# Splitting the last depthwise tile, its layer norm and half of the next product by token halves

**Profile.** The page is one execution under the profiler, slowest core; times in us unless marked ns, Lnnn a source line. Parts: engine busy times, 40 slices in busy tenths (PEclk is TensorE's granted clock), DMA queues, the critical chain, the costliest instruction groups (busy, mean ns, idle before and its releaser), DMA issues.

```text
span 1081.6 us, 14272 instructions
## 1 busy us (share of the span) xinstructions
PE 1061.5 (98%) x4935; PEld 885.0 (82%) x4935; DVE 702.7 (65%) x954; ACT 460.5 (43%) x687; POOL 121.9 (11%) x130
## 2 busy tenths in 40 slices
PE   9989989999999999999999999999999999999997
PEld 7777768988888888888888888898888888888885
DVE  7899886687676767623265676659776767652325
ACT  7999935344343434311134342334343434331111
POOL 2788820000000000000000020000000000000001
PEclk9999999999999999999999999999999999999999
DMA  9577414123232222432226222302332222242211
GB/s 346 140 190 157 116 39 156 40 78 108 86 102 92 100 94 97 158 115 98 97 98 214 92 103 98 116 21 89 106 99 95 97 97 97 97 156 98 98 39 78
DMA packets 34102, 118.87 MB, mean 110 GB/s; under 512 B 3728, under 2 KB 4752, under 8 KB 34064
## 3 DMA queue, kind: packets, MB, share of 16 engines
q1 hardware_dynamic: 29600, 102.10, 26.9%
q0 software_dynamic: 2448, 8.91, 4.3%
q10 hardware_dynamic: 2016, 7.34, 2.0%
HBM read 109.43 MB, written 2.10 MB: 103 GB/s over the span
## 4 chain that ended last, share of the span: by engine, by line
PE 88%; ACT 7%; DVE 2%; DMA 1%; issue 1%; SPq 1%; POOL 0%; DVEq 0%; POOLq 0%; ACTq 0%
PE ps L1033 17%; PE ps L1035 17%; PE ps L1034 17%; PE ps L1043 11%; PE ps L1045 11%; PE ps L1044 11%; ACT prods L514 2%; PE ps L1181 1%; ACT wh L455 1%; ACT diagh L494 1%; ACT diagl L495 1%; DMA raw<-d_weights 1%; ACT wl L457 1%; DVE ps L783 1%; SPq L349 0%
## 5 line engine op out<-in xcount | busy, mean ns | idle before, releaser
L1033 PE MATMUL ps<-xh,wh 128*128 128x512 f32 x816 | 317.8, 389 | 0.3 <-DVE wl L716 0.2
L1034 PE MATMUL ps<-xl,wh 128*128 128x512 f32 x816 | 317.5, 389 | 0.0
L1035 PE MATMUL ps<-xh,wl 128*128 128x512 f32 x816 | 317.5, 389 | 0.0
L716 DVE TENSOR_TENSOR wl<-raw,wh 128x1024 fp32r<-128x1024 f32 x71 | 87.1, 1230 | 164.6 <-ACT wh L455 162.9
L1033 PEld LDWEIGHTS ps<-xh,wh 128*128 128x128 f32 x816 | 153.2, 188 | 32.7 <-DVE wl L716 0.6
L1035 PEld LDWEIGHTS ps<-xh,wl 128*128 128x128 f32 x816 | 153.2, 188 | 32.1
L1034 PEld LDWEIGHTS ps<-xl,wh 128*128 128x128 f32 x816 | 153.2, 188 | 31.8
L455 ACT ACTIVATE wh<-raw 128x1024 fp32r<-128x1024 f32 x84 | 88.3, 1055 | 176.4 <-PE ps L1045 170.8
L1043 PE MATMUL ps<-wh,hh 128*128 128x512 f32 x352 | 137.1, 389 | 0.0
L1045 PE MATMUL ps<-wh,hl 128*128 128x512 f32 x352 | 136.9, 389 | 0.0
L1044 PE MATMUL ps<-wl,hh 128*128 128x512 f32 x352 | 136.9, 389 | 0.0
(11 more groups left out here) (137 smaller groups left out, 1484.6 us busy)
## 6 DMA issues: line engine op xcount, KB each, us to landing
raw<-d_weights SPq DMA_DIRECT2D x178, 512.0 KB, 3.3
wl<-raw POOLq DMA_DIRECT2D x13, 512.0 KB, 6.9
xraw<-d_x_fm SPq DMA_DIRECT2D x8, 256.0 KB, 5.4
res<-d_x_tm SPq DMA_DIRECT2D x4, 512.0 KB, 7.3
res<-d_rows POOLq DMA_DIRECT2D x4, 512.0 KB, 5.0
brow<-d_rows ACTq DMA_DIRECT2D x3, 512.0 KB, 3.9
grow<-d_rows ACTq DMA_DIRECT2D x3, 512.0 KB, 6.1
brow_n<-d_rows ACTq DMA_DIRECT2D x3, 512.0 KB, 7.8
```

Of the source, the lines that this page charges most:

```text
L716: eng.tensor_tensor(l, raw[:, u % RAW, :], h.bitcast(f32), ALU.subtract).then_inc(w_lo, 1)
L1033: eng.matmul(ps[:, bank, cols], a, xh[:, k, cols], start=(k == 0), stop=False)
L1034: eng.matmul(ps[:, bank, cols], a, xl[:, k, cols], start=False, stop=False)
L1035: mm = eng.matmul(ps[:, bank, cols], b, xh[:, k, cols], start=False, stop=(k == KD - 1))
```

**Old kernel.**

| what | value |
|---|---|
| median of 3 runs | 1083.2 us |
| span of the profiled execution | 1081.6 us |
| TensorE busy | 1061.5 us (98%) |
| VectorE busy | 702.7 us (65%) |
| ScalarE busy | 460.5 us (43%) |
| GpSimd busy | 121.9 us (11%) |
| first matmul of conv_out starts at | 155.43 us |

**Task.**

```python
def conformer_conv_module(x, w_in, b_in, w_dw, b_dw, ln_g, ln_b, w_out, b_out):
    h = x @ w_in + b_in
    a, gate = jnp.split(h, 2, axis=-1)
    h = a * jax.nn.sigmoid(gate)
    h = causal_depthwise_conv(h, w_dw, b_dw)        # width 31
    h = jax.nn.silu(layer_norm(h, ln_g, ln_b))
    return h @ w_out + b_out
...
        x = layer_norm(DEEPNORM_ALPHA * x + y, norm1_g[i], norm1_b[i])
```

**Change tried.** Tile 7 has 20 taps on TensorE (16 before), 11 on GpSimd (8 before) and none on VectorE (7 before), all in two halves of 256 tokens, in two banks of PSUM. Its sum, the transposes, the statistics, the root, the normalization and conv_out's first half go by halves of the tokens too. The first half's values are normalized by VectorE, the second half's by ScalarE. Both fillers there (32 and 12 transposes) are gone. The sigmoid of tile 7 stands two products earlier, VectorE's first statistics come behind the sum of tile 6, and weight unit 17 gets its low part by DMA like units 4 to 16. The residual is no longer multiplied ahead of time: GpSimd's DMA adds the output bias divided by alpha, from a row in SBUF, and the sum of the first norm multiplies by alpha. The diff is cut: declarations, `lo`, waits that only count one root more, and unchanged lines are left out.

```diff
-PE_TAPS = [5, 5, 5, 5, 5, 5, 5] + [16]
-GP_TAPS = [9, 9, 9, 9, 9, 9, 9] + [8]
+PE_TAPS = [5, 5, 5, 5, 5, 5, 5] + [20]
+GP_TAPS = [9, 9, 9, 9, 9, 9, 9] + [11]
...
-LAST_EARLY = [0, 1, 1, 1, 2, 4]
-BY_DMA = range(LEAD + 1, U_CONV_OUT + 1)
+LAST_EARLY = [0, 2, 3, 3, 3, 4]
+BY_DMA = range(LEAD + 1, U_CONV_OUT + 2)
+HCOLS = SEQ // 2
+HALVES = [slice(0, HCOLS), slice(HCOLS, SEQ)]
+HT = NT // 2
...
+        def add_last(h):
+            j = KD - 1
+            for i in range(1, GP_TAPS[j]):
+                if h == 0 and i == GP_TAPS[j] - 2:
+                    lo(BY_DMA[-1])
+                n = adds_before(j) + h * (GP_TAPS[j] - 1) + i - 1
+                eng.wait_ge(gp_prod, products_before(j) + h * GP_TAPS[j] + i + 1)
+                eng.wait_ge(gp_add, n)
+                eng.tensor_tensor(gsum[:, j % 2, HALVES[h]], gsum[:, j % 2, HALVES[h]], prods[:, n % PRODS, 0:HCOLS],
+                                  ALU.add).then_inc(gp_add, 1)
         add_products(0, range(1, AT_ONCE))
         lo(LEAD + 1)
         add_products(0, range(AT_ONCE, GP_TAPS[0]))
         for j in range(1, KD):
             for u in (2 * j + LEAD, 2 * j + 1 + LEAD):
-                if u in BY_DMA:
+                if u in BY_DMA and u < BY_DMA[-1]:
                     lo(u)
-            add_products(j, range(1, GP_TAPS[j]))
+            if j < KD - 1:
+                add_products(j, range(1, GP_TAPS[j]))
             if 1 <= j <= NT:
-                eng.wait_ge(res_mul, j)
-                eng.dma_start(res[:, j - 1, :], rows_d[R_BO1:R_BO1 + 1, :].partition_broadcast(P),
-                              accum_op=ALU.add).then_inc(res0_ok, 16)
-        mixer_root(0, 1, 0, NT)
+                if j == 1:
+                    eng.wait_ge(xtm_in, 16 * NT)
+                    eng.wait_ge(bo1_ok, 1)
+                eng.dma_start(res[:, j - 1, :], brow[:, :], accum_op=ALU.add).then_inc(res0_ok, 16)
+        add_last(0)
+        add_last(1)
+        for h in range(2):
+            mixer_root(h, h + 1, h * HT, HT)
         for n in range(2):
             for t in range(NT):
-                norm_root(1 + n * NT + t, n * NT + t + 1, t)
+                norm_root(ROOTS + n * NT + t, n * NT + t + 1, t)
...
+        def last_products(h, first, last):
+            j = KD - 1
+            for i in range(first, last):
+                k = DV_TAPS[j] + i
+                c = C_CDW_W + j * TAPS + k
+                if i == 0:
+                    eng.wait_ge(conv_c, j - 1)
+                    dst = gsum[:, j % 2, HALVES[h]]
+                else:
+                    n = adds_before(j) + h * (GP_TAPS[j] - 1) + i - 1
+                    eng.wait_ge(gp_add, n - PRODS + 1)
+                    dst = prods[:, n % PRODS, 0:HCOLS]
+                k += h * HCOLS
+                eng.activation(dst, glu[:, j % 2, k:k + HCOLS], ACT.Copy, scale=par[:, c:c + 1]).then_inc(gp_prod, 1)
...
-            if 1 <= j <= NT:
-                if j == 1:
-                    eng.wait_ge(xtm_in, 16 * NT)
-                eng.activation(res[:, j - 1, :], res[:, j - 1, :], ACT.Copy, scale=ALPHA).then_inc(res_mul, 1)
+            if j == 1:
+                eng.wait_ge(bo1_in, 16)
+                eng.activation(brow[:, :], brow[:, :], ACT.Copy, scale=1.0 / ALPHA).then_inc(bo1_ok, 1)
             if j < len(LAST_EARLY):
                 diagonals(KD - 1, range(last_at, last_at + LAST_EARLY[j]))
                 last_at += LAST_EARLY[j]
...
             for i in range(AT_ONCE, GP_TAPS[j]):
                 diagonals(j + 1, ahead[:2])
                 ahead = ahead[2:]
+                if j == KD - 2 and i == GP_TAPS[j] - 2:
+                    sigmoid(KD - 1)
                 products(j, i, i + 1)
             if ahead:
                 diagonals(j + 1, ahead)
-        his([U_CONV_OUT + 1, U_CONV_OUT + 2])
+        eng.wait_ge(glu_s, KD)
+        eng.wait_ge(dw_pe, KD - 2)
+        eng.activation(gluh[:, 1, PAD:CW], glu[:, 1, PAD:CW], ACT.Copy).then_inc(glu_hi, 1)
+        last_products(0, 0, AT_ONCE)
+        table_of(ACT.Silu)
+        ct_out(KD - 3)
+        last_products(0, AT_ONCE, AT_ONCE + 3)
+        his([U_CONV_OUT + 1])
+        last_products(0, AT_ONCE + 3, GP_TAPS[KD - 1])
+        last_products(1, 0, 3)
+        ct_out(KD - 2)
+        his([U_CONV_OUT + 2])
+        last_products(1, 3, 7)
+        his([U_CONV_OUT + 3])
+        last_products(1, 7, GP_TAPS[KD - 1])
+        eng.wait_ge(res0_ok, 16 * NT)
         row(brow[:, :], R_BO2, bo_in)
-        ct_out(KD - 2)
-        table_of(ACT.Silu)
-        eng.wait_ge(ct_stat, 1)
-        ct_out(KD - 1)
-        ahead = {2: U_CONV_OUT + 3, 3: U_CONV_OUT + 4, 5: U_CONV_OUT + 5, 7: U_CONV_OUT + 6}
-        for k in range(KD):
-            eng.wait_ge(zt, k + 1)
-            if k >= 2:
-                eng.wait_ge(x_lo, X0 + k - 1)
-            eng.activation(slb[:, k % 2, :], ps[:, 4 + k % 2, :], ACT.Silu, scale=par[:, C_CLN_G + k:C_CLN_G + k + 1],
+        last_ct_out(0)
+        ahead = {10: U_CONV_OUT + 4, 12: U_CONV_OUT + 5, 14: U_CONV_OUT + 6}
+        for i in range(2 * KD):
+            h, k = divmod(i, KD)
+            eng.wait_ge(zt, i + 1)
+            if i >= 2:
+                eng.wait_ge(x_lo, X0 + i - 1)
+            eng.activation(slb[:, i % 2, HALVES[h]], ps[:, FM[i % 2], 0:HCOLS], ACT.Silu, scale=par[:, C_CLN_G + k:C_CLN_G + k + 1],
                            bias=par[:, C_CLN_B + k:C_CLN_B + k + 1]).then_inc(sl, 1)
-            eng.wait_ge(sl, k + 1)
-            eng.activation(xh[:, k, :], slb[:, k % 2, :], ACT.Copy).then_inc(x_hi, 1)
-            if k in ahead:
-                his([ahead[k]])
+            eng.wait_ge(sl, i + 1)
+            eng.activation(xh[:, k, HALVES[h]], slb[:, i % 2, HALVES[h]], ACT.Copy).then_inc(x_hi, 1)
+            if i == 3:
+                last_ct_out(1)
+            if i == 4:
+                eng.wait_ge(rstd_ok, 2)
+                eng.wait_ge(nmr_ok, 1)
+                for t in range(HT, NT):
+                    eng.activation(ctm[:, t, :], ctm[:, t, :], ACT.Identity, scale=rstd[:, t:t + 1],
+                                   bias=nmr[:, t - HT:t - HT + 1]).then_inc(zc_b, 1)
+            if i in ahead:
+                his([ahead[i]])
...
+        def conv_half(h):
+            j = KD - 1
+            eng.wait_ge(gp_add, adds_before(j) + (h + 1) * (GP_TAPS[j] - 1))
+            eng.wait_ge(dw_pe, j + 1 + h)
+            eng.wait_ge(ct_pe, j - 1)
+            c = C_CDW_B + j
+            eng.scalar_tensor_tensor(out=cbuf[:, j % 2, HALVES[h]], in0=gsum[:, j % 2, HALVES[h]], scalar=par[:, c:c + 1],
+                                     in1=ps[:, LAST_BANK[h], HALVES[h]], op0=ALU.add, op1=ALU.add).then_inc(conv_c, 1)
+        def variance(h):
+            eng.wait_ge(ct_pe, KD + h)
+            for t in range(h * HT, (h + 1) * HT):
+                ins = eng.bn_stats(stats[:, t, 2, :], ps[:, CT, t * P:(t + 1) * P])
+            ins.then_inc(ct_stat, 1)
+            eng.wait_ge(ct_stat, h + 1)
+            eng.wait_ge(st_ok, seq[0])
+            for t in range(h * HT, (h + 1) * HT):
+                ins = eng.bn_aggr(mv[:, t, :], stats[:, t, :, :].rearrange("p a b -> p (a b)"))
+            ins.then_inc(var_ok, 1)
+        def normalized(part):
+            for t in range(HT):
+                c = ctm[:, t, ZC_PARTS[part] * P:ZC_PARTS[part + 1] * P]
+                eng.tensor_scalar(c, c, mv[:, t, 0:1], rstd[:, t:t + 1], ALU.subtract, ALU.mult).then_inc(zc, 1)
+        eng.wait_ge(ct_ok, 4)
+        stats_of(0, 0, 0, HALF)
+        conv_half(0)
+        stats_of(1, 0, 0, HALF)
+        eng.wait_ge(ct_ok, KD - 1)
+        stats_of(0, 1, HALF, D - P)
+        variance(0)
+        stats_of(1, 1, HALF, D - P)
         eng.wait_ge(var_ok, 1)
         eng.wait_ge(rstd_ok, 1)
-        eng.wait_ge(ct_ok, KD)
-        def normalized(part):
-            for t in range(NT):
-                c = ctm[:, t, ZC_PARTS[part] * P:ZC_PARTS[part + 1] * P]
-                eng.tensor_scalar(c, c, mv[:, t, 0:1], rstd[:, t:t + 1], ALU.subtract, ALU.mult).then_inc(zc, 1)
         for part in range(3):
             normalized(part)
-        ahead = {2: U_CONV_OUT + 3, 3: U_CONV_OUT + 4, 5: U_CONV_OUT + 5, 7: U_CONV_OUT + 6}
-        for k in range(KD):
-            eng.wait_ge(x_hi, X0 + k + 1)
-            eng.tensor_tensor(xl[:, k, :], slb[:, k % 2, :], xh[:, k, :].bitcast(f32), ALU.subtract).then_inc(x_lo, 1)
-            if k < 2:
-                normalized(3 + k)
-            if k == 2:
-                los([U_CONV_OUT + 2])
-            if k in ahead:
-                los([ahead[k]])
+        ahead = {2: U_CONV_OUT + 2, 4: U_CONV_OUT + 3, 10: U_CONV_OUT + 4, 12: U_CONV_OUT + 5, 14: U_CONV_OUT + 6}
+        for i in range(2 * KD):
+            h, k = divmod(i, KD)
+            eng.wait_ge(x_hi, X0 + i + 1)
+            eng.tensor_tensor(xl[:, k, HALVES[h]], slb[:, i % 2, HALVES[h]], xh[:, k, HALVES[h]].bitcast(f32),
+                              ALU.subtract).then_inc(x_lo, 1)
```

(158 more changed lines are left out.)

**Predicted.** The prediction took the chain through GpSimd's adds and first root to conv_out's start as the bound. Gain 3.6 us, less 2 for the norm's stall and 0.7 for the clock, about 1 us: 1082.2 us, range 1078.8 to 1085.2.

**After the run.** Change in run time: +0.61%.

The changed kernel takes 1090.2 us, median of 4 runs (1089.42 to 1090.82), against 1083.24 us before (1082.97 to 1083.46): a ratio of 1.0061 with a 95% interval of 1.005 to 1.0073. It is slower by about 7 us. The profiled executions span 1087.4 us after and 1081.6 us before.

A forecast was written before the change was run, and what follows sets the result against it.

The forecast's parts named there:

- what conv_out gives back: In conv_out's first half, part of the earlier start is lost again: 2 us to the second half's norm.
- 3.6 us of gain at conv_out's start: At conv_out's first matmul: start near 151.8 us instead of 155.43, as the first root comes 2.5 us earlier.
- 2 us for the second half's norm: In conv_out's fourth and fifth tile: roots and two ScalarE passes, about 2.1 us each, stall TensorE 2 us.
- 0.7 us for the clock: On TensorE after its longer idle: a clock at 0.50 costs 0.5 to 1 us, 0.7 in the sum.
- GpSimd's twenty halves: GpSimd's 20 half adds ahead of both roots: worth ten whole ones, 14.5 to 15.5 us from about 130.4 us.
- From the root to conv_out: Between the first root's end and conv_out's first matmul: some 3.1 us needed, against 4.25 before.
- The residual's share is off the path: The change to the residual was said to lie off the critical path; no time was put in the sum.
- The way to the other side: Strongest slower case: GpSimd's halves cost nearly 1.0 us each, root near 154 us, kernel about 1087 us; slower: 0.20.

**Why the prediction was wrong.**

The main cause: the change makes the stretch with conv_out's first half 6.2 us longer (41.95 us against 35.74 from its first matmul to the residual's transposes in its second half) and starts it only 0.33 us earlier. That adds up to 5.9 us, and the two profiled executions differ by 5.8 (1087.4 and 1081.6 us). Two orders of instructions in the engines' queues are behind it. With the splits of three weight units one half tile later the kernel took 1086.20 us instead of 1090.3; with GpSimd's first root ahead of the last six adds it took 1084.75 us; with both it took 1080.37 us, 0.3% less than before the change. So the cost of these two orders, 0.9% of the time, is more than the whole loss.

**The step that failed: what conv_out gives back.** The forecast was 3.6 us of gain at conv_out's start, less 2 us for the second half's norm and 0.7 us for the clock, and nothing else. For the 2 us the traces have 6.2. The norm's stall itself was of the right kind and somewhat smaller: of the 16 half tiles (0 to 15, one k-tile for one half of the tokens) in which that half of conv_out now goes, number 5 is 1.38 us late. Another 0.5 us are for the most part four more transposes that now lie inside, at 0.11 us each. The largest part had no term in the forecast: the two passes over the token halves hold each of four weight units until the second pass. ScalarE then stands at the slot of a unit that isn't needed yet, with the next half tile in its queue behind that wait, and VectorE likewise: three half tiles start 2.85, 2.84 and 2.98 us behind the one before instead of 1.61, 1.61 and 1.36, and with what follows them they cost 4.3 us. With the splits one place later in both queues those three waits were gone and the kernel took 0.4% less. The diff showed it: TensorE frees a slot at the end of half tiles 9, 11, 13 and 15, and the `ahead` lists ask for the first three behind half tiles 10, 12 and 14 in the queues of two engines that run ahead of TensorE. I looked at whether the next unit would be there in time (it is), not at what stands behind its wait. In the trace ScalarE waits 1.99 us ahead of the first of these splits, and the silu behind it starts at 173.84 us though TensorE had its input ready by 171.44. The Trainium skill, "TensorE: Matmul & The Clock Gate", section "Architectural detail: the array is 16× 32×32, not 1× 128×128", says that ScalarE's and VectorE's queues are strictly first in, first out. The trace agrees.

**The start of conv_out: right mechanism, gain mis-sized, 3.6 us forecast and 0.33 measured.** In a second trace of the changed kernel conv_out even started 0.17 us later than before. The forecast said that both roots stand behind all 20 adds and that TensorE stands meanwhile; both are so, and putting the root between the adds took the wait from 6.07 to 1.2 us. Three sizes were off:
- GpSimd's twenty halves: 14.5 to 15.5 us forecast, by halving the whole ones, from 130.4 us on. They started at 131.31 us and ended at 149.39, 18.1 us with the DMA issue between. Half the columns took 0.748 us, more than half of 1.326, with a start every 0.88 us, and ScalarE's products came late once, behind a weight split. The two root instructions took 0.24 and 0.73 us instead of 1.09 and 1.06, which gave 1.2 us back. The root ended at 150.55 us against 148.7.
- From the root to conv_out: 3.1 us forecast, 4.55 measured. The clock's cost sits here. The granted clock was 0.59 in the 3.8 us behind the wait; with fillers (transposes that nobody reads) in the wait it was 1.00, and from the root to conv_out it took 3.19 us, the 3.1 of the forecast and 1.36 us less. The forecast had put the clock at 0.5 to 1 us. In the second trace it was 0.50 for 5.8 us and reached into conv_out's first half tile, which took 0.7 us more.
- The transposes ahead of tile 6's taps, the point from which these stages are counted, began 0.83 us later, at 126.96 instead of 126.13 us. In all six traces of the changed kernel and its variants that point lies between 126.8 and 128.4 us, and in the two without its earlier diagonals at 125.85 and 126.13. ScalarE, which the chain of waits goes through there, makes four pairs of diagonals more before that point (55 against 51). That they are the cause is argued, not shown: traces with the same instructions ahead of that point differ by more than these 0.83 us.

**"The residual's share is off the path" was wrong.** With the bias added from a row in SBUF and no multiplication of the residual ahead of time, and nothing else changed, the kernel took 1081.47 us against 1083.97, a ratio of 0.9969. It takes four multiplications of 1.05 us off ScalarE and puts one back, in a stage where ScalarE is busy without a gap (20.00 of 20 us in three of the four windows of 20 us from 20 to 100 us). That this is where the gain comes from is not shown, as the same edit also changes the transfers.

**The way to the other side** that was named, GpSimd's halves at 1.0 us each and a root at 154 us, did not come: 0.88 us and 150.55. The slower outcome came from conv_out's own queues, which the forecast had not on its list.

**What the token halves are worth.** The changed kernel with both waits mended has a ratio of 0.9970, the residual's part alone 0.9969. So nothing in these runs shows a gain from the halves themselves: counted from the transposes ahead of tile 6's taps conv_out begins 6.4 us sooner (22.39 us against 28.82 with the residual's part alone), but nearly all of it is spent on that point's own later start (2.5 us) and on conv_out's longer first half (3.1 us, of which 2.1 are the second half's norm, at half tiles 4 and 5). Whether the residual's gain holds inside the changed kernel as well was not tried.

**What to carry to other kernels.**

When a loop is cut in two passes, list for every buffer in a ring when it comes free now, and look what stands in the queue behind the wait for it: a split or copy that is needed late belongs behind the work that is needed next, though it waits for the same event. When a short dependent step (a root, a sum) shares an engine with a run of bulk work, its place in that queue is part of the critical path; put it where its input is ready. And two gaps that show as TensorE's waits in series can be priced one by one from the trace: here the single moves gave 0.4% and 0.5%, and both together 0.9%.

**What the hardware showed that I had not expected.**

GpSimd's add of 128x256 took 0.748 us and that of 128x512 1.335 us in the changed kernel: 2.29 ns for a column and about 0.16 us fixed, and between two dependent ones another 0.13 us. The Trainium skill, "GPSIMD Engine Reference", section "3.1 Elementwise — side-by-side cycle accounting", has some 2.6 cycles for an element of this operation; at its 1.2 GHz that makes, as an estimate, 0.55 us for 256 more columns. Here the two sizes differ by 0.587 us, 6% more, and the measurement decides. The small operations ahead of the root took 0.24 us on 128x2 and 1.08 us on 128x4; why isn't shown. After 6.07 us of waiting TensorE had a granted clock of 0.59 for the next 3.8 us, and in a second execution of the same kernel, after 6.05 us, one of 0.50 for 5.8 us. Fillers, which do nothing for the result, kept it at 1.00 and were worth 1.36 us in the trace.
